# Hybrid attention and RWKV-7 layer on eight cores: the place of the own gates' weight slots, and of the second half's row scores

### What does this kernel compute?

```python
h = rms_norm(x, g_pre[l]) * (1.0 + scale[:, None, :]) + shift[:, None, :]
proj = jnp.einsum('btd,dp->btp', h, w_in[l])
q, k, v, g_att, rwkv_in, g_rwkv = jnp.split(proj, split_idx, axis=-1)
y_att = axial_gqa_attention(q, k, v, q_norm_g[l], k_norm_g[l])
rwkv_in = centered_shift(rwkv_in, shift_taps[l])
r, kr, vr, wd, ad = jnp.split(rwkv_in, rwkv_idx, axis=-1)
y_rwkv = bidir_rwkv7(r, kr, vr, wd, ad, ...)
mixed = jnp.concatenate([y_att * jax.nn.silu(g_att), y_rwkv * jax.nn.silu(g_rwkv)], axis=-1)
out = jnp.einsum('btm,md->btd', mixed, w_out[l])
x = x + gate[:, None, :] * rms_norm(out, g_post[l])
```

### Which lines change?

The eight gate slots leave `project`. `HO`, the core's own normalised tokens, moves into the buffer that lives through both blocks, and `Attention.gate_slot` multiplies the slots in steps 3, 4 and 5, with three homes for their weights in the scan's ring buffers. GA's tanh is taken from PSUM in step 3, its product in step 4, and the gating of both halves behind the last step. In `project` the key's rotation, the norm of q and the key's split stand between r's slots; `UPW`, `UPA` and `START` are loaded two slots later, after the gate sums have been stored. Half 0's nine outputs lie in steps 0 and 1; half 1's row scores are issued at the end of step 1 and at three places in step 2, each with its maximum.

```diff
-    size = {"VT": NU * PAIRS * P, "WD": UW, "AD": UW, "VA": KVH * NP * P, "K0": T, "Q": PAIRS * CH, "GA": PAIRS * CH,
+    size = {"VT": NU * PAIRS * P, "WD": UW, "AD": UW, "VA": KVH * NP * P, "K0": T, "Q": PAIRS * CH, "EDGE": KD * 2, "GA": PAIRS * CH,
             "GR": PAIRS * CH, "R": 2 * PAIRS * CH, "RV": PAIRS * CH, "UPW": PAIRS * P, "UPA": PAIRS * P}
     LEFT = sb("LEFT", [P, sum(size.values())])
     at = 0
-    g["GATES"] = LEFT[:, sum(list(size.values())[:6]):][:, 0:D]
...
+    start_of = lambda name: sum(list(size.values())[:list(size).index(name)])
+    g["GATES"] = LEFT[:, start_of("UPW"):][:, 0:D]
+    g["HO"] = LEFT[:, start_of("EDGE"):][:, 0:KD * HALO].rearrange("p (k n) -> p k n", k=KD)
...
-        HO = sb("HO", [P, KD, HALO])
+        HO = g["HO"]
+        SCRATCH = sb("SCRATCH", [P, XW])
...
-                for n in range(WRING, SLOTS):
+                for n in range(WRING, FULL + GATED):
                     load(n)
                     if n < WRING + KD:
                         load_gate(n - WRING)
                     if n == WRING + KD + 1:
                         sp.wait_ge(g_gate, KD)
                         sp.dma_start(gate_sums, GSUM).then_inc(s_gate, 16)
-
+                    if n == WRING + KD + 3:
+                        sp.wait_ge(s_gate, 16)
                         sp.dma_start(g["UPW"], w_up).then_inc(s_up, 16)
                         sp.dma_start(g["UPA"], a_up).then_inc(s_up, 16)
                         sp.dma_start(g["START"][:, :], consts[:, CC["start"]:CC["start"] + SC]).then_inc(s_start, 16)
@@ -280,7 +284,6 @@
                             spill(p)
                 sp.wait_ge(s_up, 32)
                 sp.wait_ge(s_start, 16)
-                sp.wait_ge(s_gate, 16)
...
+                act.wait_ge(d_kk, PAIRS)
+                job = ("norm", 10)
+                act.wait_ge(d_q, 1)
+                root(job, RIN[:, 0:HALF])
+                act.wait_ge(d_rope, 1)
+                act.wait_ge(p_mm, FULL)
+                for kv in range(KVH):
+                    act.activation(KHL[halves(kv), kv], K0[halves(kv), :], ACT.Copy).then_inc(a_kh, 1)
                 act.wait_ge(p_own, 2 * PAIRS)
                 act.wait_ge(g_gate, KD)
                 for j in range(PAIRS):
                     last = act.activation(R[:, j, 0], PS[:, j // 2, (j % 2) * HALO + 1:(j % 2) * HALO + 1 + CH], ACT.Copy, scale=prm("rtap", PAIRS + j))
                 last.then_inc(a_own, 1)
-                act.wait_ge(d_kk, PAIRS)
-                job = ("norm", 10)
-                act.wait_ge(d_q, 1)
-                root(job, RIN[:, 0:HALF])
-                act.wait_ge(d_r, 1)
-                act.activation(R[:, :, 1, :], R[:, :, 0, ::-1], ACT.Copy)
-
-                act.wait_ge(d_rope, 1)
-                act.wait_ge(p_mm, FULL)
-                for kv in range(KVH):
-                    act.activation(KHL[halves(kv), kv], K0[halves(kv), :], ACT.Copy).then_inc(a_kh, 1)
-                act.wait_ge(p_own, 3 * PAIRS)
-                act.wait_ge(s_gate, 16)
-                act.activation(GA, PS[:, 4, :].rearrange("p (j n) -> p j n", j=PAIRS), ACT.Copy)
                 act.wait_ge(d_rope, 2)
                 for kv in range(KVH):
                     for h in range(2):
                         for r in range(2):
                             part = act.activation(by_head(QH, kv, h)[halves(r)], Q[halves(h), 2 * kv:2 * kv + 2, :], ACT.Copy)
                     part.then_inc(a_qh, 1)
-                act.wait_ge(p_own, 4 * PAIRS)
-                act.activation(GR, PS[:, 5, :].rearrange("p (j n) -> p j n", j=PAIRS), ACT.Copy).then_inc(a_own, 1)
+                act.wait_ge(d_r, 1)
+                act.activation(R[:, :, 1, :], R[:, :, 0, ::-1], ACT.Copy)
 
             @block.vector
             def _(dve):
@@ -639,6 +636,16 @@
                 dve.wait_ge(g_cos, 1)
                 dve.tensor_tensor(K0, KB[0][:, 0:T], KKB[0][:, 0:T], ALU.add).then_inc(d_rope, 1)
 
+                inverse_norms(PAIRS + 1)
+                dve.scalar_tensor_tensor(out=Q, in0=Q, scalar=prm("q_g"), in1=four(RIN[:, 0:HALF]), op0=ALU.mult, op1=ALU.mult).then_inc(d_q, 1)
+                for kv in range(KVH):
+                    dve.wait_ge(a_kh, kv + 1)
+                    dve.tensor_tensor(KHL[halves(1 - kv), kv], K0[halves(kv), :], KHL[halves(kv), kv].bitcast(F32), ALU.subtract).then_inc(d_kl, 1)
+                rope((("rot", 2),), KKB[1][:, 0:HALF], 2, Q, lambda k: own_sin, four)
+                dve.wait_ge(d_misc, 3)
+                dve.wait_ge(g_cos, 2)
+                dve.tensor_tensor(Q, four(KB[1][:, 0:HALF]), four(KKB[1][:, 0:HALF]), ALU.add).then_inc(d_rope, 1)
+
                 dve.wait_ge(a_own, 2)
...
-                inverse_norms(PAIRS + 1)
-                dve.scalar_tensor_tensor(out=Q, in0=Q, scalar=prm("q_g"), in1=four(RIN[:, 0:HALF]), op0=ALU.mult, op1=ALU.mult).then_inc(d_q, 1)
-                rope((("rot", 2),), KKB[1][:, 0:HALF], 2, Q, lambda k: own_sin, four)
-                dve.wait_ge(d_misc, 3)
-                dve.wait_ge(g_cos, 2)
-                dve.tensor_tensor(Q, four(KB[1][:, 0:HALF]), four(KKB[1][:, 0:HALF]), ALU.add).then_inc(d_rope, 1)
-
-                for kv in range(KVH):
-                    dve.wait_ge(a_kh, kv + 1)
-                    dve.tensor_tensor(KHL[halves(1 - kv), kv], K0[halves(kv), :], KHL[halves(kv), kv].bitcast(F32), ALU.subtract).then_inc(d_kl, 1)
...
-                    for j in range(PAIRS):
+                def own(group, bank, width, js=range(PAIRS)):
+                    for j in js:
...
-                own(1, 0, HALO)
+                own(1, 0, HALO, (0,))
                 pe.wait_ge(d_q, 1)
                 for k in range(2):
                     rotate(k, K0[:, k * HALF:(k + 1) * HALF])
                 norms(PAIRS + 1)
-                own(2, 4, CH)
+                own(1, 0, HALO, (1, 2))
                 pe.wait_ge(d_q, 2)
                 rotate(2, Q.rearrange("p j n -> p (j n)"))
-                own(3, 5, CH)
...
@@ -862,6 +859,8 @@
             def _(sp):
                 for i in range(PAIRS * NSTEP):
                     R.load(sp, i)
+                    for n in A.LOADED_BEHIND.get(i, ()):
+                        A.load(sp, n)
...
-WOVEN = ((0, ((0, 1), (2,), ())), (0, ((3, 4), (5,), ())), (0, ((6,), (7,), (8,))),
-         (1, ((0, 1), (2,), ())), (1, ((3, 4), (5, 6), ())), (1, ((7,), (8,), ())))
+WOVEN = ((0, ((0, 1), (2, 3), (4,))), (0, ((5,), (6, 7), (8,))), (1, ((), (), ())),
+         (1, ((0, 1), (2,), (3,))), (1, ((4,), (5,), (6,))), (1, ((7,), (8,), ())))
+
+
+GATES_AT = {3: ((0, 1), (2,), (3,)), 4: ((), (), (4, 5)), 5: ((6,), (7,), ())}
 
 
 class Attention:
 
-    def __init__(self, sem, g, m, R):
-        self.g, self.m, self.R = g, m, R
+    LOADED_BEHIND = {1: (0, 1, 2), 5: (3, 4, 5), 6: (6, 7)}
+    HOMES = 3
+
+    def __init__(self, sem, g, m, R, w_slots):
+        self.g, self.m, self.R, self.w_slots = g, m, R, w_slots
+        chunks = lambda a, c, n: a[:, c:c + n]
+        sa, rh = m["SA"][:, :, :, :].rearrange("p c h n -> p c (h n)"), m["RH"][:, :, :]
+        self.homes = [(chunks(sa, 20, 2), chunks(sa, 22, 2)), (chunks(rh, 20, 2), chunks(rh, 22, 2)), (chunks(sa, 18, 2), chunks(rh, 18, 2))]
+        self.s_gw = [sem(f"gate_slot_loaded{u}") for u in range(self.HOMES)]
+        self.p_gate, self.a_gr = sem("gate_slot_projected"), sem("own_gate_taken")
         K0, COLS = g["K0"], PAIRS * CH
         self.PB = [K0[:, u * COLS:(u + 1) * COLS] for u in range(2)]
         spare = m["INV"][:, 1].rearrange("p k a b -> p (k a b)")
@@ -1216,6 +1226,26 @@
         self.a_tg, self.d_gate, self.d_rd, self.d_nx, self.d_o = (sem(n) for n in ("attention_gate_tanh", "attention_gate_ready", "inverse_sums", "normalised", "gated"))
         self.rows_bank = lambda n: 6 if n in (1, 3) else 4
         self.scores_bank = lambda n: (6, 4)[n % 2]
+
+    def load(self, sp, n):
+        if n >= self.HOMES:
+            sp.wait_ge(self.p_gate, n - self.HOMES + 1)
+        for part in range(2):
+            rows = self.w_slots[GA_ + n][:, part * KD // 2:(part + 1) * KD // 2]
+            sp.dma_start(self.homes[n % self.HOMES][part].rearrange("p c n -> p (c n)").rearrange("p (k n) -> p k n", n=P), rows).then_inc(self.s_gw[n % self.HOMES], 16)
+
+    def gate_slot(self, pe, n):
+        group, j = divmod(n, PAIRS)
+        if n == 0:
+            pe.wait_ge(self.d_mx, 2 * PAIRS)
+        if n == PAIRS:
+            pe.wait_ge(self.d_gate, 1)
+        pe.wait_ge(self.s_gw[n % self.HOMES], 32 * (n // self.HOMES + 1))
+        for k in range(KD):
+            home = self.homes[n % self.HOMES][2 * k // KD].rearrange("p c n -> p (c n)")
+            at = slice(k % (KD // 2) * P, (k % (KD // 2) + 1) * P)
+            last = pe.matmul(self.g["PS"][:, 5, j * CH:(j + 1) * CH], home[:, at], self.g["HO"][:, k, 1:CH + 1], start=(k == 0), stop=(k == KD - 1))
+        last.then_inc(self.p_gate, 1)
 
     def pads(self, pool):
```

(81 more changed lines are left out.)

### What does the profiler show before the change?

One profiled execution on the slowest core, in us unless ns is written; L12 is line 12 of the kernel. 1 busy time (PEld: TensorE's weight loads), 2 busy tenths in 40 slices (PEclk: granted clock), 3 DMA queues, 4 the chain that ended last, 5 costly groups with the idle time before them and its releaser, 6 DMA issues.

```text
span 560.2 us, 10559 instructions; the slowest of 8 cores (554.9 to 560.2 us)
## 1 busy us (share of the span) xinstructions
PE 476.4 (85%) x4314; PEld 381.9 (68%) x4314; DVE 359.0 (64%) x620; ACT 213.4 (38%) x461; POOL 217.9 (39%) x298
## 2 busy tenths in 40 slices
PE   0489999999999989769877887879897899999973
PEld 0246889999999977636545556668786777668851
DVE  2678355564838137696738779998899745274543
ACT  4444483323343113447522464454543311312211
POOL 0030147444444010000078805995598488600000
PEclk9989999999999999999966797999999999999996
DMA  8999413524233266411010111000103303003001
GB/s 238 311 291 284 159 39 90 190 99 165 81 119 131 84 223 175 143 30 30 28 29 0 30 28 29 24 9 29 30 1 109 120 2 114 2 1 115 4 1 37
DMA packets 22817, 50.80 MB, mean 91 GB/s; under 512 B 1904, under 2 KB 13680, under 8 KB 22768
## 3 DMA queue, kind: packets, MB, share of 16 engines
q1 hardware_dynamic: 22768, 50.12, 28.4%
HBM read 44.34 MB, written 5.77 MB: 89 GB/s over the span
## 4 chain that ended last, share of the span: by engine, by line
PE 26%; DVE 19%; POOL 7%; issue 4%; ACT 2%; DVEq 0%; ACTq 0%; POOLq 0%
PE PS L1596 5%; POOL XS L1182 3%; POOL TMP L1180 3%; DVE INV L1196 3%; PE PS L1605 2%; PE PS L1861 2%; PE PS L1583 2%; DVE MX L1272 2%; PE PS L1349 2%; PE PS L1328 1%; DVE INV L1278 1%; DVE PLACE L1524 1%; PE PS L929 1%; DVE RATES L954 1%; PE PS L1074 1%
## 5 line engine op out<-in xcount | busy, mean ns | idle before, releaser
L721 PE MATMUL PS<-HH,SPLIT 128*128 128x390 f32 x528 | 105.0, 328 | 1.0 <-DVE X L604 1.0
L721 PEld LDWEIGHTS PS<-HH,SPLIT 128*128 128x128 f32 x528 | 86.2, 190 | 6.4 <-issue 5.8
L1182 POOL TENSOR_TENSOR XS<-XS,TMP 128x31 f32<-128x31 f32 (+15 forms) x124 | 74.3, 599 | 9.7
L1180 POOL TENSOR_TENSOR TMP<-NT,XS 128x31 f32<-128x31 f32 (+15 forms) x124 | 69.9, 564 | 9.7
L296 POOL TENSOR_TENSOR SPLIT<-WR,SPLIT 128x1024 fp32r<-128x1024 f32 x11 | 26.6, 2419 | 104.5 <-ACT SPLIT L352 104.5
L1524 DVE TENSOR_TENSOR PLACE<-PS,RH 128x512 f32<-128x512 f32 (+1 forms) x60 | 37.1, 633 | 36.0 <-PE PS L1596 35.9
L721 PE MATMUL PS<-HL,SPLIT 128*128 128x390 f32 (+1 forms) x264 | 57.1, 325 | 0.5 <-DVE HL L576 0.5
L600 DVE SCALAR_TENSOR_TENSOR X<-PS,PRM,X 128x128 f32<-128x128 f32 x72 | 19.4, 344 | 45.7 <-ACT X L390 45.7
L1596 PE MATMUL PS<-PLACE 128*128 128x128 f32 x288 | 43.6, 293 | 2.0 <-DVE PLACE L1524 2.0
L611 DVE RECIPROCAL X<-X 128x1024 f32<-128x1024 f32 (+1 forms) x6 | 36.1, 6012 | 12.6 <-ACT X L400 12.6
L721 PEld LDWEIGHTS PS<-HL,SPLIT 128*128 128x128 f32 x264 | 43.1, 189 | 0.8 <-DVE HL L576 0.8
(11 more groups left out here) (265 smaller groups left out, 987.2 us busy)
## 6 DMA issues: line engine op xcount, KB each, us to landing
WR<-in_w_slots SPq DMA_DIRECT2D x27, 512.0 KB, 4.8
LEFT<-in_w_ada SPq DMA_DIRECT2D x24, 256.0 KB, 9.7
keys<-X SPq DMA_DIRECT2D x8, 576.0 KB, 4.6
KR<-keys SPq DMA_DIRECT2D x12, 384.0 KB, 3.6
X<-in_xt SPq DMA_DIRECT2D x8, 520.0 KB, 10.4
RSTD<-in_w_ada SPq DMA_DIRECT2D x4, 512.0 KB, 4.0
LEFT<-in_w_ada SPq DMA_DIRECT2D x4, 512.0 KB, 4.3
CS<-in_w_ada SPq DMA_DIRECT2D x4, 256.0 KB, 9.9
```

Source lines behind the costliest of these rows:

```text
L721: m = pe.matmul(PS[:, slot_banks(n) + b, 0:hi - lo], w[:, n % 2, k, :], h[:, k, lo:hi], start=(k == 0 and term == 0), stop=(k == KD - 1 an ...
L1180: link(pool.tensor_tensor(t, NT[:, j + 1:32, j].unsqueeze(2).broadcast_to((P, low, left)), XS[:, j, 0:left].unsqueeze(1).broadcast_to((P, ...
L1182: step = pool.tensor_tensor(XS[:, j + 1:32, 0:left], XS[:, j + 1:32, 0:left], t, ALU.add)
```

### How long did it take before?

| What | Value |
|---|---|
| Time, median of 3 runs | 564.75 us (561.69 to 580.05) |
| The profiled execution's own time | 562.01 us |
| Its span on the slowest core | 560.2 us |
| Busy, of the span | TensorE 85%, VectorE 64%, ScalarE 38%, GpSimd 39% |
| Own slots in the first block (line 761) | 256 matmuls, 30.6 us |
| The second block's first matmul | at 233.76 us |

### What was expected?

The prediction took the kernel, where the change acts, as bound by chains passing between TensorE and VectorE, with little slack on TensorE. From the profiled 562 us, -11 - 7 + 9 gave 553 us, range 545 to 561.

### What happened to the run time?

The kernel now needs 1.2% more time.

The changed kernel took 569.86 us (median of 4 runs, 568.92 to 573.41), against 564.92 us for the kernel before; the ratio is 1.0122, with a 95% interval of 1.0082 to 1.0162. It is slower, by some 5 to 9 us.

What follows compares the result with a forecast made beforehand.

Steps and rivals of the forecast that it cites:

- The base: Starting point of the prediction's sum: the profiled 562 us of the kernel before.
- The first block loses eight gate slots: End of the projection: without the slots the next block starts near 222.5 us instead of 233.8, removing 11 us.
- The row scores leave the tail: Second half's row scores: 12 us of TensorE-VectorE alternation removed, about 5 us still paid inside steps 1 and 2; minus 7.
- The gate slots in steps 3 to 5: 16 added matmuls, 16.5 us; filling just TensorE's 7.6 us of idle time, they put 9 us back onto the path.
- The way to slower: Step 3 stays at granted clock 0.63: slots cost twice, fill no idle time, add some 25 us, ending at 569 us.

### Why was the prediction wrong?

The prediction was 553 us (545 to 561); the changed kernel took 569.9 us, 1.2% slower than before. The main cause is the weaving of the second half's row scores into steps 0 to 2 of the preparation, and within it one position: VectorE takes the second of the four maxima behind five decay instructions, TensorE idles 3.0 us for it, and its granted clock then stands at 0.50 until the step's end. With that one maximum moved ahead of the decays the changed kernel took 565.2 us, ratio 0.9989 to the kernel before (0.9965 to 1.0014): no loss is left, and no gain either. The 9 us of gain that were forecast are missing beyond that, as the first block gave less and steps 0 to 2 took more than was priced.

Point by point, with stretches as medians over the eight cores:

- **The base.** The sum started at the profiled execution of before, 562.0 us; that kernel's median is 564.9. This is 3 us of the miss. In that execution the tail of step 2, in which row scores and maxima alternate, took 20.1 us on the median core; in the same kernel with only GpSimd's inversion shortened or started earlier it took 22.2 and 22.9, which may be why that execution was quick.
- **The first block loses eight gate slots: -11 us predicted, -7.8 measured.** The mechanism held, the size didn't. The prediction had r's last slot end at 213.5 us by its weights, and some 7 us of copies behind it. It ended at 217.9, behind a rotation for which TensorE waited 1.45 us for VectorE, and what ended the block was VectorE, which from 208.0 to 225.4 us ran nine groups with hardly a gap: rotation, q's reciprocal (3.35), key split (3.43), r's taps (2.28), q's split (3.46). The work that had been hidden behind the gate slots was the new bound. Its rows were in the trace of the kernel before (17.9 us from 212.4 to 230.3), and weren't added up. In four variants of the changed kernel the block ended 0.8 to 1.6 us later, so the gain is 6 to 8 us.
- **The row scores leave the tail: -7 us net predicted, +3.5 measured.** This step failed. The tail fell by 9.4 us (20.1 to 10.7), but steps 0 and 1 grew by 5.2 us, some 2 of them with the gates' move, and step 2 by 7.7, where the prediction allowed 5 us in all. It priced each score (1.2 us) and maximum (1.5 us) by its length and at the full clock, and not by the order of VectorE's queue. With twelve unused matmuls in TensorE's wait, and the wait kept, step 2 fell from 20.7 to 17.1 us and the kernel took 565.6 us (ratio 1.0008): 3.6 of the 7.7 us are the half clock. With the maximum ahead it was 16.4. The remaining 3.4 us are put down to the added scores and maxima; no run isolates them. The Trainium skill, "TensorE: Matmul & The Clock Gate", section "What's actually happening", says that "the default state is throttled, and activity releases the throttle". The trace agrees: behind the idle wait the score took 2.08 us, behind the filled one 1.19.
- **What the tail was worth.** The 20 us tail wasn't all on the path either, which the prediction didn't see. GpSimd's inversion of the first pair's blocks, some 45 us from turning to inverse, starts at step 2's end and ran beside the tail. With the scores woven and the gates left in the first block the kernel took 574.5 us, ratio 1.0154: the tail was 7.9 us shorter, and steps 3 to 5, with the same work, 7.1 us longer, as VectorE waited 4 to 7 us for GpSimd and its own instructions, with GpSimd beside them for longer, took 2.8 us more. Started some 9 us earlier in the changed kernel, the inversion was waited for no more, but the stretch of steps 3 to 5 fell by only 0.5 us, as the gate slots fill the same time. There the late inversion alone isn't what binds.
- **The gate slots in steps 3 to 5: +9 us predicted, +8.7 measured.** The size held, and in part by luck. The prediction took 16.5 us of matmuls, less all of TensorE's 7.6 us of idle time. In the changed kernel with the scores put back in one piece the slots took 15.3 us, TensorE's idle time in the stretch fell only from 7.7 to 4.0 us, and the other matmuls got 3 us shorter, as the granted clock of the stretch rose from 0.81 to 0.94 (medians over the cores). The clock, which the prediction feared, gave what the idle time didn't. In that kernel the stretch was 53.8 us against 45.7 before, and it took 566.9 us, ratio 1.0035 (1.0017 to 1.0052).
- **The way to slower.** The prediction had the slots run at the low clock of step 3, for 569 us. That the time came out there is a coincidence, as the way wasn't this one: on the slowest core step 3 had 0.88 after, for 0.63 before, as the slots kept TensorE busy. The clock fell one step earlier.

The profiled executions' own sum: 562.0 - 7.8 + 3.5 + 8.7 + 1.1 = 567.5 us by the median stretches, against 569.1 on the slowest core. Moving the maximum and filling the wait lowered the ratio by some 6 to 8 us, where step 2 became 3.6 to 4.3 us shorter. On the median core over all runs they gained 3.3 and 2.6 us (563.4 to 560.1 and 560.8); the rest is that the changed kernel's slowest core stood 4.7 us above its median core, and theirs about 3. In the profiled execution two of its cores took 59.6 us for steps 3 to 5 and six 54.4 or less; why is open. The 2 us of steps 0 and 1 that came with the gates' move go with TensorE idle for 9.0 us ahead of the block and its first matmuls at 1.62 us for 0.89; the rest of that growth goes with the outputs moved there. Neither was isolated further.

### What carries over to other kernels?

Work that is woven into a busy step is priced by where it stands in the other engine's queue: find the instruction that will release it, count what stands ahead of that, and ask whether TensorE will idle long enough to lose its clock for all that follows. Before a serial tail is counted as a gain, look for what runs beside it on an engine off the path, since work that is moved ahead of that engine's start delays what it runs: here 7.9 us saved in the tail came back as 7.1 us behind it. When a filler is taken from the end of a block, add up the engine that was hidden behind it, as it is the new bound.

### What did the runs show of the hardware?

One idle wait of 3.0 us on TensorE cost 3.6 us by the clock behind it, and twelve matmuls with no use (3.02 us) took that back. With the wait itself taken away another one, of 2.4 us in place of 1.58, was followed by the lower clock on all eight cores, and the step was only 0.7 us shorter still. GpSimd's work slows VectorE's fp32 instructions with two SBUF inputs: 0.55 us alone, 0.84 to 0.93 us beside the inversion. The Trainium skill, "SBUF — State Buffer", section "Who interferes with whom", says that such an instruction contends with a GpSimd instruction that reads SBUF, and one with at most one SBUF input, outside the 2-port perf modes, doesn't. The trace agrees: the masking of products out of PSUM took 0.55 us a piece in the kernel before, with GpSimd busy and idle, and in the one with the short inversion. At the first block's end the changed kernel shows both sides of it:

```profile
214.94 3.43 DVE L643 TENSOR_TENSOR SPLIT<-LEFT,SPLIT 64x1024 fp32r<-64x1024 f32 x2
214.98 2.30 POOL L334 TENSOR_TENSOR X<-LEFT,CS 128x512 f32<-128x512 f32 x1 [9.58 <-DVE LEFT L640]
```

In the kernel before the same two ran apart:

```profile
221.47 1.27 POOL L331 TENSOR_TENSOR X<-LEFT,CS 128x512 f32<-128x512 f32 x1 [17.26 <-DVE LEFT L651]
...
224.30 2.47 DVE L659 TENSOR_TENSOR SPLIT<-LEFT,SPLIT 64x1024 fp32r<-64x1024 f32 x2
```

Side by side they took 3.43 and 2.30 us, apart 2.47 and 1.27: each lost about 1 us. Each pair is seen once, and no run isolates it.
